# Scan of a chunked linear recurrence: ScalarE takes half of one copy, the mask becomes two block copies, and the filler matmuls are dealt out anew

## The edit

The two copies after `su` are shared: VectorE takes the even head's, ScalarE the odd head's, and TensorE waits for both. The masking multiply of a 128x128 tile becomes two 64x64 copies into a tile that is zeroed once. Both scalings of the old state stand ahead of the wait for `su`. The zeroing of the state moves from ahead of the inverse to behind it, and TensorE waits for the inverse's last result ahead of the scan. Side steps: one gate unit moves from the last pair to the one before, and the remainder goes first to the places after `su` and after the output, not to those after `sx`; in the last pair the 34 steps then leave 14 of the 16 places after `sx` empty. Two small tiles swap addresses.

```diff
--- before.py
+++ after.py
@@ -28,7 +28,7 @@
 AW = 2048
 QP = 8
 
-GATES_BEFORE, SIDE_PRE, SIDE_IN, SIDE_NORM, SIDE_BONUS, SIDE_AMAT, SIDE_ROWS, SIDE_INV = (0, 3, 7, 10, 16), (3, 2, 3, 2), 8, 4, 20, (2, 2, 2, 3), (3, 2, 2, 2, 2), 22 * (0,)
+GATES_BEFORE, SIDE_PRE, SIDE_IN, SIDE_NORM, SIDE_BONUS, SIDE_AMAT, SIDE_ROWS, SIDE_INV = (0, 3, 7, 11, 16), (3, 2, 3, 2), 8, 4, 20, (2, 2, 2, 3), (3, 2, 2, 2, 2), 22 * (0,)
 FAR = 1e30
 EPS = 1e-6
 GN_EPS = 64e-5
@@ -188,9 +188,9 @@
         Xs = at("inv_x", 196.5, [P, NCH, C])
         AmT = at("a_level", 152, [P, 2, NCH, C])
         Aab = at("a_ab", 200.5, [P, NCH, C])
-        xs = at("scan_x", 205, [P, P])
+        xs = stat[:, 160:288]
         TT2 = at("inv_t_twice", 152, [P, NCH, 2, C])
-        se = stat[:, 288:352]
+        se = at("scan_state", 205.25, [P, C])
         e_end = stat[:, 96:112]
 
         yT, yc, ysq = at("y_t", 200.5, [P, T]), at("y_centred", 181, [P, T]), at("y_squares", 185, [P, T])
@@ -392,7 +392,7 @@
             counts.update({f"inv{i}": SIDE_INV[i] for i in range(22)})
 
             rest = total - sum(counts.values())
-            first = sorted(range(3 * NCH), key=lambda i: (i % 3, i))
+            first = sorted(range(3 * NCH), key=lambda i: (i % 3 == 0, i))
             counts.update({f"scan{i}": rest // len(first) + (first.index(i) < rest % len(first)) for i in range(3 * NCH)})
             plan, n = {}, 0
             for place, k in counts.items():
@@ -872,6 +872,7 @@
 
                 pe.wait_ge(E("vr_even"), 4 * p + 4)
                 pe.wait_ge(E("vr_odd"), 5 * p + 5)
+                pe.wait_ge(E("inv_sb"), 12 * p + 12)
                 for c in range(NCH):
                     n = NCH * p + c
                     pe.wait_ge(E("state"), n + 1)
@@ -880,9 +881,10 @@
                     pe.wait_ge(E("sx_sb"), n + 1)
                     if c in (0, 8):
                         pe.wait_ge(E("inv_twice"), 2 * p + c // 8 + 1)
-                    pe.matmul(MB[:, 0:P], TT2[:, c], xs[:], start=True, stop=True).then_inc(E("su_full"), 1)
+                    pe.matmul(MB[:, 0:P], TT2[:, c], xs, start=True, stop=True).then_inc(E("su_full"), 1)
                     side(p, f"scan{3 * c + 1}")
-                    pe.wait_ge(E("su_sb"), n + 1)
+                    pe.wait_ge(E("su_even"), n + 1)
+                    pe.wait_ge(E("su_odd"), n + 1)
                     if c < NCH - 1:
                         pe.matmul(PT2[:, 0:P], BKt[:, c, :], SV[:, 1, c], start=True, stop=True).then_inc(E("ss_full"), 1)
                     if c in (8, 12):
@@ -1447,6 +1449,7 @@
                 if p == 0:
                     for hh in range(2):
                         V(v.memset(AM[krows[hh], :, 1, hh, :], 0.0))
+                    V(v.memset(xs, 0.0))
                 def masked(dst, src, m, signal=None):
                     V(v.tensor_tensor(dst, src, m.unsqueeze(1).to_broadcast([64, 8, C]), ALU.mult), signal)
 
@@ -1466,8 +1469,6 @@
                     for kind in range(2):
                         V(v.tensor_copy(SV[hi_, kind, 4 * f:4 * f + 4, 0, :], bank[hi_, :, 0, :]), E("vr_even") if kind else None)
 
-                V(v.memset(SV[lo_, 0, 0, 0, :], 0.0))
-                V(v.memset(SV[hi_, 0, 0, 1, :], 0.0), E("state"))
                 dve.wait_ge(E("bk_tr"), 4 * p + 4)
 
                 def level_of(i):
@@ -1497,15 +1498,17 @@
                         if lv < 5:
                             V(v.tensor_tensor(rows(Tm, hf), rows(Tm, hf), PT2[:, bank[hf]], ALU.add))
                         V(v.tensor_tensor(TT[:, ch[hf]] if lv < 5 else TT2[:, ch[hf], 0, :], TT[:, ch[hf]], S2[:, bank[hf]].rearrange("p (c t) -> p c t", t=C), ALU.add), E("inv_sb"))
+                V(v.memset(SV[lo_, 0, 0, 0, :], 0.0))
+                V(v.memset(SV[hi_, 0, 0, 1, :], 0.0), E("state"))
                 for c in range(NCH):
                     n = NCH * p + c
                     dve.wait_ge(E("sx_full"), n + 1)
-                    V(v.tensor_tensor(xs[:], PV[:, 0:P], blocks, ALU.mult), E("sx_sb"))
-                    V(v.tensor_scalar(se[lo_, :], SV[lo_, 0, c, 0, :], e_end[lo_, c:c + 1], None, ALU.mult))
+                    for hh, r in enumerate(rows2):
+                        V(v.tensor_copy(xs[r, C * hh:C * hh + C], PV[r, C * hh:C * hh + C]), E("sx_sb") if hh else None)
+                    for hh, r in enumerate(rows2):
+                        V(v.tensor_scalar(se[r, :], SV[r, 0, c, hh, :], e_end[r, c:c + 1], None, ALU.mult))
                     dve.wait_ge(E("su_full"), n + 1)
-                    for hh, r in enumerate(rows2):
-                        V(v.tensor_copy(SV[r, 1, c, hh, :], MB[r, C * hh:C * hh + C]), E("su_sb") if hh else None)
-                    V(v.tensor_scalar(se[hi_, :], SV[hi_, 0, c, 1, :], e_end[hi_, c:c + 1], None, ALU.mult))
+                    V(v.tensor_copy(SV[lo_, 1, c, 0, :], MB[lo_, 0:C]), E("su_even"))
                     if c < NCH - 1:
                         dve.wait_ge(E("ss_full"), 15 * p + c + 1)
                         for hh, r in enumerate(rows2):
@@ -2119,6 +2122,8 @@
 
                 for c in range(NCH):
                     side_out(p, f"scan{3 * c}")
+                    act.wait_ge(E("su_full"), NCH * p + c + 1)
+                    A(a.activation(SV[hi_, 1, c, 1, :], MB[hi_, C:P], ACT.Copy), E("su_odd"))
                     if c % 4 == 0 and c:
                         y_rows(c // 4 - 1)
                     side_out(p, f"scan{3 * c + 1}")
```

## The computation

```python
def rwkv7_scan(r, decay, k, v, a_in, b_in):
    # S is indexed [value, key]
    def step(state, inp):
        r_t, w_t, k_t, v_t, a_t, b_t = inp
        sa = jnp.einsum('bhvk,bhk->bhv', state, a_t)
        state = (state * w_t[:, :, None, :] + sa[..., None] * b_t[:, :, None, :]
                 + v_t[..., None] * k_t[:, :, None, :])
        y = jnp.einsum('bhvk,bhk->bhv', state, r_t)
        return state, y
...
    proj = h @ w_in[l]            # the columns of the merge gates and of r, k, v come from here
    g_attn = proj[..., OFF_MERGE:OFF_MERGE + D_MODEL]
    g_rwkv = proj[..., OFF_MERGE + D_MODEL:]
    merged = jax.nn.sigmoid(g_attn) * y_attn + jax.nn.sigmoid(g_rwkv) * y_rwkv
```

## Baseline

| | before |
|---|---|
| time, median of 3 (lowest to highest) | 2732.69 us (2731.15 to 2737.38) |
| profiled execution, time / span | 2731.15 us / 2729.3 us |
| PE busy | 2634.8 us, 97% |
| VectorE, ScalarE, GpSimd busy | 48%, 30%, 38% |
| PE's share of the chain that ended last | 78% |

### Its profile

One profiled execution on the slowest core, in us unless ns is written; L12 is line 12 of the kernel. 1 busy time (PEld: TensorE's weight loads), 2 busy tenths in 40 slices (PEclk: granted clock), 3 DMA queues, 4 the chain that ended last, 5 costly groups with the idle time before them and its releaser, 6 DMA issues.

```text
span 2729.3 us, 42831 instructions
## 1 busy us (share of the span) xinstructions
PE 2634.8 (97%) x17184; PEld 2150.5 (79%) x17184; DVE 1319.5 (48%) x2475; ACT 819.5 (30%) x1623; POOL 1039.3 (38%) x1310
## 2 busy tenths in 40 slices
PE   6999999999999999999899899999999998999999
PEld 5778787777877878787787788788887887877777
DVE  4225343445857667585533533543435006477643
ACT  3344343536214131321213311211113103455531
POOL 2322332323233132321367433344444555444452
PEclk9999999999999999999999999999999998999999
DMA  4111111111101010111432211111111113111122
GB/s 134 41 38 47 51 40 51 47 39 46 49 24 59 21 47 27 34 48 63 158 124 77 78 39 47 39 47 47 42 44 47 47 51 96 39 47 40 47 109 85
DMA packets 203989, 153.92 MB, mean 56 GB/s; under 512 B 5264, under 2 KB 183824, under 8 KB 203280
## 3 DMA queue, kind: packets, MB, share of 16 engines
q1 hardware_dynamic: 186256, 106.44, 13.2%
q10 hardware_dynamic: 17536, 44.74, 4.4%
HBM read 128.10 MB, written 23.07 MB: 55 GB/s over the span
## 4 chain that ended last, share of the span: by engine, by line
PE 78%; DVE 14%; ACT 6%; issue 1%; DMA 1%; POOL 1%; DVEq 0%; ACTq 0%; SPq 0%; POOLq 0%
PE gemm L621 19%; PE gemm L623 19%; PE gemm L622 19%; ACT prob L2377 3%; DVE neg_logits L1804 2%; DVE prob L1819 2%; PE scores L672 1%; PE weighted L699 1%; PE scores L869 1%; PE probs_t L684 1%; PE probs_t L866 1%; PE scores L1044 1%; PE scores L858 1%; PE probs_t L887 1%; DVE stats L1808 1%
## 5 line engine op out<-in xcount | busy, mean ns | idle before, releaser
L582 POOL CAST w_hi<-w_raw 128x512 fp32r<-128x512 f32 x346 | 240.5, 695 | 1570.1 <-PE gemm L623 1504.0
L621 PE MATMUL gemm<-h_hi,w_hi 128*128 128x512 f32 x1904 | 779.3, 409 | 10.9 <-ACT q_t L2021 7.6
L623 PE MATMUL gemm<-h_hi,w_lo 128*128 128x512 f32 x1904 | 746.9, 392 | 0.0
L622 PE MATMUL gemm<-h_lo,w_hi 128*128 128x512 f32 x1904 | 745.4, 391 | 0.0
L584 POOL TENSOR_TENSOR w_lo<-w_raw,w_hi 128x256 fp32r<-128x256 f32 x692 | 590.7, 854 | 54.7
L621 PEld LDWEIGHTS gemm<-h_hi,w_hi 128*128 128x128 f32 x1904 | 360.0, 189 | 90.4 <-issue 22.5
L623 PEld LDWEIGHTS gemm<-h_hi,w_lo 128*128 128x128 f32 x1904 | 358.9, 189 | 78.3
L622 PEld LDWEIGHTS gemm<-h_lo,w_hi 128*128 128x128 f32 x1904 | 360.3, 189 | 65.2 <-issue 1.9
L1586 DVE TENSOR_TENSOR scaled_product<-gemm,norm_rstd 128x512 f32<-128x512 f32 x108 | 74.7, 691 | 310.7 <-PE gemm L623 308.6
L1284 DVE CUSTOM_DVE_ANT_0 neg_logits<-scores,bias_tile 128x128 f32<-128x128 f32 (+1 forms) x192 | 67.6, 352 | 148.7 <-PE scores L672 142.9
L621 PE MATMUL gemm<-xn_hi,w_hi 128*128 128x512 f32 x288 | 116.9, 406 | 2.6 <-DVE xn_lo L1732 2.2
(11 more groups left out here) (511 smaller groups left out, 4528.7 us busy)
## 6 DMA issues: line engine op xcount, KB each, us to landing
w_raw<-in_w_in SPq DMA_DIRECT2D x73, 512.0 KB, 3.9
w_raw<-in_a_w_in SPq DMA_DIRECT2D x48, 512.0 KB, 3.8
gates_scratch<-o_f ACTq DMA_DIRECT2D x32, 256.0 KB, 2.0
merge_gates<-gates_scratch ACTq DMA_DIRECT2D x4, 2048.0 KB, 15.0
w_raw<-in_a_w_out SPq DMA_DIRECT2D x16, 512.0 KB, 3.8
w_raw<-in_b_w_in SPq DMA_DIRECT2D x16, 512.0 KB, 3.9
x_rows<-in_x SPq DMA_DIRECT2D x8, 512.0 KB, 8.3
w_raw<-in_w_out SPq DMA_DIRECT2D x8, 512.0 KB, 3.9
```

What stands on the lines that cost most here:

```text
L582: Q(pool.tensor_copy(weight_part(u, 0, ks), raw[:, s, ks, :]))
L621: pe.matmul(dst, w_high, hi(k, h), start=first, stop=False)
L622: pe.matmul(dst, w_high, lo(k, h), start=False, stop=False)
L623: m = pe.matmul(dst, w_low, hi(k, h), start=False, stop=last)
```

## On the chip

Run time went up by 0.96%.

The changed kernel takes 2759.28 us (median of 4 runs, 2754.85 to 2760.96) against 2732.88 us before: 26.4 us more, ratio 1.0096, 95% interval 1.0082 to 1.0111. It is slower, as forecast, but by twice the forecast 13 us, and the time lies just above the range.

A forecast was written before the change was run, and what follows sets the result against it. The prediction took TensorE to bound the scan, with short waits inside each chunk. Its terms, -2 + 9.7 + 4 + 2, gave about +13 us, so 2746 us, between 2726 and 2757 us.

The forecast's parts named there:

- the new copies: Where places keep their steps, the shared copy after su and the longer mask after sx nearly cancel, about -2 us.
- the 14 places after `sx`: Last pair: 14 chunks lose the step after sx, 0.69 us each, and the wait grows by as much, +9.7 us.
- the later starts: Each scan's first sx waits for the inverse and the state's zeroing, about 1 us in 4 scans, +4 us.
- ScalarE coming late: After sx: ScalarE empties a handful of gemm halves ahead of su's copy, which delays it, about +2 us.
- a credit of 15 us: After su: one copy on each engine saves 0.24 us a chunk, about 15 us over 64 if all exposed.
- a charge of 12 us: After sx: the mask goes from 0.29 to about 0.48 us, 0.19 us later in every chunk, 12 us over 64.
- The way to the other side: Scan: the 22.8 us wait after su vanishes, longer mask copies stay hidden except in the last pair, about 2724 us.

The follow-up runs named there:

- Tables alone: Kernel before with only the gate unit moved to the third pair and the remainder dealt after su and after the output: 2740.26 us against 2734.51 us.
- copies alone: Kernel before with only two block copies replacing the mask after sx and su's copy shared by VectorE and ScalarE: 2736.09 us against 2734.57 us.

## Review

### Why the loss was twice the forecast

The direction was right and the size was not. The forecast was a sum of four terms: -2 us for the new copies, +9.7 us for the 14 places after `sx` that the last scan loses, +4 us for the later starts, +2 us for ScalarE coming late. The -2 us is itself a difference of two terms that nearly cancel: a credit of 15 us for sharing the copy after `su` between two engines, and a charge of 12 us for the longer mask after `sx`. (`sx`, `su` and `ss` are the three matmuls of a chunk's chain, in this order; a step is one of the independent gemm steps placed between them.) The kernel lost 26.4 us (2759.28 us, where 2726 to 2757 us had been given as the range).

**The main cause.** The loss is time in which TensorE waits for VectorE inside the chunks, and two parts of the change make most of it, about equally: 14 chunks of the last scan have no gemm step beside the mask any more, and the mask itself became 0.19 us longer in all 64 chunks, of which the usual chunks hide nothing. With the merge-gate unit (16 gemm steps) put back in the last pair the loss against the kernel before fell from 26.4 to 16.4 us; with the one masking multiply put back it fell to 15.8 us. In the traces, the stretch from the first to the last `sx`, which grew by 20.1 us, shrank by 8.7 and by 9.6 us. The third part, 5.1 us of the stretch, is the second scaling ahead of VectorE's copy. These prices overlap with a gain in other chunks and are not to be added up.

Both large parts stood in the forecast at about their price (9.7 and 12 us; undoing them gave back 10.0 and 10.6 us). The largest part of the 13 us by which the forecast fell short is that the gain set against them did not come: VectorE's half of the shared copy was late behind the second scaling, 7.7 us of time when that was undone. The waits of TensorE's weight loads in the four scans, before and after, show it term by term: ahead of `su` (for the mask) they rose from 7.5 to 30.5 us, 23.0 us, where the mask and the empty places had been put at 12 + 9.7; ahead of `ss` (for VectorE's copy) they fell from 22.8 to 14.6 us, 8.2 us, where 15 us had been credited; 2.1 us are new where ScalarE's half is last (2 forecast), and 5.7 us at the starts (4 forecast). Only the credit is far off. These are waits and not time: what undoing each part gave back in time stands below.

**The empty places: right.** +9.7 us was forecast from 14 times 0.69 us; putting the unit back gave 8.7 us of the stretch. A chunk of the last scan takes 3.41 us with two steps and 3.43 us before with three: the step after `sx` had been free, filling time that now stands empty. Where it went, in the third scan, it only lengthens the work.

**The new copies: the step that failed is the credit of 15 us for the shared copy.** The single prices were right: the pair of block copies takes 0.48 us against 0.29 us, and where nothing delays VectorE the shared copy cuts the wait ahead of `ss` from about 0.39 to 0.17 us. But the credit took VectorE's half to start when `su` is ready, and the change had also put a second scaling ahead of it, for which the sum had no term. With that scaling alone put back behind the copy the wait falls to 7.4 us, 15.4 us less than before: the credit in full, but for 3.3 us in which ScalarE's half is last, the term that the forecast had put at 2. The way to the other side that the forecast gave, in which the whole 22.8 us go and the mask stays hidden but in the last pair, failed on both conditions.

Where a gain shows is not the same in every chunk either: the tables decide which copy shows in which chunk. Before, 28 chunks had a second step after `sx`, enough to hide the longer mask; the new tables take those away, so the mask's 0.19 us shows everywhere. And the new tables put a second step after `su` in 22 chunks, which hides the old copies there: with the new tables and the old copies the wait ahead of `ss` was already down to 14.9 us, and the same five-step chunk takes 4.61 us with the old copies and 4.80 us with the new ones. In the other 42 chunks the shared copy does gain (3.43 us with the old copies, 3.22 us with the shared copy and the old multiply), and the longer mask takes it back (3.41 us). The reverse pairing shows it too: with the old tables, chunks with two steps after `sx` fell from 4.10 to 3.90 us with the new copies. Tables alone cost 5.8 us and copies alone 1.5 us, 7.3 us together, of the 26.4 us; the rest is their meeting, the place of the scaling, the starts and what stays open. The meeting is read from the chunk lengths; no kernel was run with both and nothing else.

**The place of the scaling: left out of the forecast.** In the changed kernel the copy practically never waits for `su` (0.4 us in all, for its own scaling): it waits for VectorE. Two scalings take 0.54 us, just what the chunk leaves, but 0.90 to 1.60 us in 19 chunks, each of which overlaps GpSimd's work on weights or on the next pair's rows. With the second scaling put back the stretch was 5.1 us shorter and the loss in time 18.7 instead of 26.4 us (the intervals of the two just overlap), and one chunk of the last scan fell from 4.38 to 3.57 us. The Trainium skill, on the page "SBUF — State Buffer", section "Who interferes with whom", states that `tensor_scalar` can enter a mode in which it contends with GpSimd for a port pair that one of them holds for a whole instruction. The trace agrees as far as it goes: a single scaling takes 0.25 us alone and up to 0.79 us beside GpSimd, longer by less than one GpSimd operation (0.73 us), while VectorE's copies out of PSUM after `su` stay at 0.216 to 0.218 us, 14 of them beside GpSimd. Which mode the scalings ran in no trace shows.

**The starts: too large.** TensorE does wait 1.4 us at each scan's first `sx`, but undoing it brought the last `sx` only 2.8 us forward, 2.1 us of them ahead of the first scan, and gave back 1.6 us of the time, less than the intervals tell apart. The first chunk took 0.35 us longer in three scans, and in the last scan ScalarE's half of the copy then stood behind four load issues of 1.78 us, most of which the late start had covered.

**ScalarE's lateness: about right.** Emptying gemm halves ahead of its copy lengthens three chunks by 0.54 us (5.34 against 4.80 us) and one by 1.0 us (4.43 against 3.42 us; this one also has a long pair of scalings, but kept 4.44 us with the second scaling put back). With a few tenths in three others that is about 3 us against 2 forecast.

**Open.** About 3 us of the 26.5 us in the profiled executions lie behind the last scan. That stretch differs by up to 9 us between the kernels of this study, in the order of the mean granted clock of the execution (0.991 to 0.988) whatever was changed in the scan, so they are put down to none of the parts.

### What to carry to other kernels

Filler work and faster latency steps bid for the same wait: price each new copy in each kind of chunk, by what the filler beside it already hides, and not once for all chunks. When a step of the chain is lengthened, put the filler beside that step; here the tables took it away just there. And an operation that can be slowed by another engine belongs behind the copy that the matmul waits for, not ahead of it: here that place was worth 5.1 us of the stretch, and it cancelled half of the gain that the shared copy had been made for.

### What the runs showed of the hardware that was not expected

- VectorE's scaling of a 64x64 tile in SBUF takes 0.25 us alone and up to 0.79 us beside GpSimd; its 64 copies of 64x64 out of PSUM after `su` did not lengthen (0.216 to 0.218 us, 14 of them beside GpSimd).
- Four load issues on ScalarE's queue held its next instruction for 1.78 us, 0.45 us each.
- With the two copies alone in the kernel before, TensorE was busy for 0.25 us of 2.3 us at the last scan's start, at a granted clock of 1.00; from 1.3 us behind that stretch its granted clock was 0.50, the 1.2 GHz level. The gaps of 0.6 us in every chunk of the changed kernel's last scan left it at 1.00.
